# Moving the four steps of the chunked attention inside a head's order of work

**Profile.** One profiled execution on the slowest core, in us unless ns is written; L12 is line 12 of the kernel. 1 busy time (PEld: TensorE's weight loads), 2 busy tenths in 40 slices (PEclk: granted clock), 3 DMA queues, 4 the chain that ended last, 5 costly groups with the idle time before them and its releaser, 6 DMA issues.

```text
span 702.9 us, 11709 instructions
## 1 busy us (share of the span) xinstructions
PE 692.9 (99%) x3989; PEld 582.3 (83%) x3989; DVE 420.1 (60%) x922; ACT 311.8 (44%) x729; POOL 231.4 (33%) x204
## 2 busy tenths in 40 slices
PE   8999999999999999999999999999999999999996
PEld 8988888888888888888888888888888887888885
DVE  6786246766754666675466667635667786433332
ACT  7753444455543444564344556334454654122200
POOL 5723132144333214333331434233243543222310
PEclk9999999999999999999999999999999999999999
DMA  9921212020052101005211110421140285514210
GB/s 298 309 62 30 61 32 60 1 60 2 1 151 61 40 21 43 19 1 151 61 30 31 31 31 1 146 65 30 31 124 5 61 273 153 158 60 129 81 59 37
DMA packets 79158, 52.73 MB, mean 75 GB/s; under 512 B 36081, under 2 KB 71937, under 8 KB 79105
## 3 DMA queue, kind: packets, MB, share of 16 engines
q1 hardware_dynamic: 79104, 52.06, 25.8%
HBM read 43.14 MB, written 8.91 MB: 74 GB/s over the span
## 4 chain that ended last, share of the span: by engine, by line
PE 91%; DVE 6%; ACT 2%; issue 1%; DVEq 0%; POOL 0%; ACTq 0%; POOLq 0%
PE acc L1490 18%; PE acc L1491 17%; PE acc L1492 17%; PE score L1490 4%; PE score L1492 3%; PE score L1491 3%; PE trans L1492 3%; PE trans L1490 3%; PE trans L1491 3%; PE score L1684 2%; PE score L1686 2%; PE trans L1704 2%; PE mixo L1491 2%; DVE logits L1393 2%; PE mixo L1492 2%; PE mixo L1490 2%
## 5 line engine op out<-in xcount | busy, mean ns | idle before, releaser
L1490 PE MATMUL acc<-x_hi,w_hi 128*128 128x512 f32 x544 | 217.3, 400 | 0.2 <-DVE gates L1258 0.2
L1491 PE MATMUL acc<-x_lo,w_hi 128*128 128x512 f32 x544 | 212.8, 391 | 0.0
L1492 PE MATMUL acc<-x_hi,w_lo 128*128 128x512 f32 x544 | 212.5, 391 | 0.0
L926 POOL TENSOR_TENSOR w_lo<-w_raw,w_hi 128x512 fp32r<-128x512 f32 x66 | 85.0, 1308 | 175.4 <-ACT w_hi L604 156.6
L1492 PEld LDWEIGHTS acc<-x_hi,w_lo 128*128 128x128 f32 x544 | 102.1, 188 | 22.2
L1490 PEld LDWEIGHTS acc<-x_hi,w_hi 128*128 128x128 f32 x544 | 102.3, 188 | 20.6 <-issue 1.9
L1491 PEld LDWEIGHTS acc<-x_lo,w_hi 128*128 128x128 f32 x544 | 102.4, 188 | 17.9
L773 ACT ACTIVATE logits<-logits,stats_b 128x128 f32<-128x128 f32 (+7 forms) x64 | 49.2, 770 | 50.4 <-DVE stats_b L1287 50.4
L1279 DVE CUSTOM_DVE_ANT_0 logits<-score,b_bias 128x384 f32<-128x384 f32 (+5 forms) x96 | 50.0, 554 | 23.1 <-PE score L1686 22.6
L782 ACT ACTIVATE p_hi<-trans 128x512 fp32r<-128x512 f32 (+1 forms) x56 | 30.8, 565 | 63.4 <-PE trans L1704 42.1
L1306 DVE TENSOR_TENSOR p_lo<-trans,p_hi 128x512 fp32r<-128x512 f32 (+1 forms) x56 | 35.8, 651 | 33.6 <-ACT p_hi L782 33.2
(11 more groups left out here) (249 smaller groups left out, 1359.3 us busy)
## 6 DMA issues: line engine op xcount, KB each, us to landing
w_raw<-in_w_in SPq DMA_DIRECT2D x68, 256.0 KB, 3.4
mixed<-gates SPq DMA_DIRECT2D x9, 512.0 KB, 4.2
mix_raw<-mixed SPq DMA_DIRECT2D x8, 576.0 KB, 5.8
wo_raw<-in_w_out SPq DMA_DIRECT2D x8, 512.0 KB, 6.7
x_res<-in_x SPq DMA_DIRECT2D x8, 512.0 KB, 3.4
out_y<-y_row SPq DMA_DIRECT2D x16, 256.0 KB, 2.1
logits<-in_x SPq DMA_DIRECT2D x4, 512.0 KB, 7.9
wo_raw<-in_w_out SPq DMA_DIRECT2D x6, 256.0 KB, 5.9
```

Source lines behind the costliest of these rows:

```text
L926: last = pool.tensor_tensor(w_lo[:, slot, cols], w_raw[:, slot, cols], w_hi[:, slot, cols].bitcast(F32), ALU.subtract)
L1490: pe.matmul(out, a_hi, b_hi, start=start, stop=False, skip_group_check=True)
L1491: pe.matmul(out, a_hi, b_lo, start=False, stop=False, skip_group_check=True)
L1492: return pe.matmul(out, a_lo, b_hi, start=False, stop=stop, skip_group_check=True)
```

**Starting point.**

| what | before |
|---|---|
| time, median of 3 runs | 705.43 us (704.8 to 705.81) |
| the profiled execution: its time, its span | 704.69 us, 702.9 us |
| TensorE busy | 692.9 us, 99% of the span |
| VectorE, ScalarE, GpSimd busy | 60%, 44%, 33% |
| chain that ended last | TensorE 91%, VectorE 6%, ScalarE 2%, issue 1% |
| longest total wait of TensorE for another engine | 1.7 us |

**Reference program.**

```python
logits = einsum(qc, kb) * d ** -0.5 - slopes * dist        # "a_scores": 64 queries x 128 keys
m      = maximum(max(logits), sink)
p      = exp(logits - m)
probs  = p / (sum(p) + exp(sink - m))                      # "a_norm"
out    = einsum(probs, vb)                                 # "a_spread" (transpose), "a_mix" (product)
a_out * silu(ag)                                           # the gate
...
h = h + concat(a, b, m) @ w_out;  y = rmsnorm(h)
```

**Patch.** The table of steps gets a new order for group A's steps in every turn. Each a_scores of step m + 1 stands directly behind a_mix of step m, for m = 0, 1, 2; the a_spread and a_norm steps move to other places too. Nothing is added or left out, and no function changes.

```diff
     (4, 0, 2): [("b_combine", 4), ("a_scores", 0), ("b_combine", 5)],
     (4, 0, 3): [("a_norm", 0)],
+    (4, 1, 1): [("a_spread", 0)],
     (4, 1, 2): [("b_mix", 1, 1), ("b_spread", 2, 0), ("b_spread", 2, 1)],
-    (4, 1, 3): [("b_scores", 6, 0), ("b_spread", 2, 2), ("b_mix", 2, 0), ("b_mix", 2, 1), ("b_scores", 6, 1)],
-    (5, 0, 0): [("b_scores", 7, 0), ("a_spread", 0), ("b_scores", 7, 1)],
-    (5, 0, 1): [("a_scores", 1)],
+    (4, 1, 3): [("a_mix", 0), ("a_scores", 1), ("b_scores", 6, 0), ("b_spread", 2, 2), ("b_mix", 2, 0), ("b_mix", 2, 1), ("b_scores", 6, 1)],
+    (5, 0, 0): [("b_scores", 7, 0), ("b_scores", 7, 1)],
+    (5, 0, 1): [("a_norm", 1)],
     (5, 0, 2): [("b_combine", 6)],
     (5, 0, 3): [("b_combine", 7)],
-    (5, 1, 1): [("a_norm", 1), ("b_mix", 2, 2)],
-    (6, 0, 0): [("b_spread", 3, 0), ("b_spread", 3, 1), ("a_scores", 2), ("a_mix", 0), ("a_spread", 1), ("m_scores", 0), ("a_norm", 2)],
+    (5, 1, 1): [("b_mix", 2, 2), ("a_spread", 1)],
+    (5, 1, 3): [("a_mix", 1), ("a_scores", 2)],
+    (6, 0, 0): [("b_spread", 3, 0), ("b_spread", 3, 1), ("m_scores", 0), ("a_norm", 2)],
     (6, 0, 1): [("b_spread", 3, 2)],
...
-    (6, 1, 0): [("b_mix", 3, 2), ("m_spread", 0), ("b_mix", 3, 3), ("m_scores", 1), ("b_low", 0)],
-    (6, 1, 1): [("a_mix", 1), ("b_squares", 0), ("m_norm", 1), ("a_scores", 3), ("m_scores", 2), ("a_spread", 2)],
+    (6, 1, 0): [("b_mix", 3, 2), ("m_spread", 0), ("b_mix", 3, 3), ("m_scores", 1), ("a_spread", 2), ("b_low", 0)],
+    (6, 1, 1): [("b_squares", 0), ("m_norm", 1), ("a_mix", 2), ("a_scores", 3), ("m_scores", 2)],
     (6, 1, 2): [("a_norm", 3), ("m_spread", 1), ("m_norm", 2), ("m_mix", 0)],
     (7, 0, 0): [("m_scores", 3), ("b_fold", 1)],
-    (7, 0, 1): [("a_mix", 2), ("m_norm", 3), ("m_spread", 2)],
+    (7, 0, 1): [("m_norm", 3), ("a_spread", 3), ("m_spread", 2)],
...
-    (7, 1, 0): [("a_spread", 3), ("m_mix", 3), ("b_squares", 1)],
+    (7, 1, 0): [("a_mix", 3), ("b_squares", 1), ("m_mix", 3)],
...
-    (7, 1, 3): [("b_gate",), ("a_mix", 3)],
+    (7, 1, 3): [("b_gate",)],
```

More of the change, by code:

```diff
@@ L127 @@
     (7, 1, 2): [("mix_first", 1), ("wo_split", 2)],
-    (7, 1, 3): [("a_mix", 3), ("mix_rest", 0), ("mix_rest", 1), ("wo_split", 3), ("b_finish", 0), ("wo_split", 4),
+    (7, 1, 3): [("mix_rest", 0), ("mix_rest", 1), ("wo_split", 3), ("b_finish", 0), ("wo_split", 4),
                 ("b_finish", 1), ("wo_split", 5), ("wo_split", 6), ("b_gate",), ("wo_split", 7), ("mix_gates", 0),
```

**Effect.** The edit cost 5.2% of the run time.

The changed kernel takes 742.24 us (median of five runs, 740.58 to 743.02) against 705.43 us before: a ratio of 1.0522, 95% interval 1.051 to 1.0533. It is 36.8 us slower, and lies above the predicted range of 713 to 727 us.

A forecast was written before the change was run, and what follows sets the result against it. The prediction took TensorE, 99% busy, to bound the kernel: 705.4 us, less 1.6 for joints, plus 10.4 for the wait at a_spread(0), plus 5 to 8 for smaller waits, taken as 720 us, range 713 to 727.

The forecast's parts named there:

- the term for the waits behind the first one: Smaller waits of TensorE, as a_scores now precedes B's work in the in-order queues: 5 to 8 us in the sum.
- the price of a wait: Any new wait of TensorE was taken to go straight into the time; at a_spread(0), 2.6 us a turn counted as 10.4 us.
- the wait at a_spread(0): TensorE arrives at about 128.1 us, a_probs is ready at 130.67: about 2.6 us standing still each turn, 10.4 us.
- The mechanism of the first: At b_spread(3, 2): exponentials now come before ScalarE takes the b_spread(3) banks, so it waits for its bank, 1 us a turn.
- b_scores: B's scores of blocks 6 and 7 wait for score banks behind a_scores(1), about 0.8 us.
- the other joints perhaps 0.2 us: Remaining joints, not named one by one, among the smaller waits: perhaps 0.2 us.
- The forecast gain: Small-tile blocks fall from seven to five per turn, about 0.2 us per block: some 0.4 us a turn, 1.6 us at most.

**Why the prediction was right in kind and wrong in size.**

The forecast was 720 us, 14.6 us more than before; the measured time is 36.8 us more. Two steps of the sum failed: the term for the waits behind the first one (5 to 8 us, measured 15.6 us of idle time), and the price of a wait, which was taken as its idle time alone (between the profiled executions, 27.2 us more idle time came with 37.9 us more span).

**The main cause.** Group A's steps were put where TensorE reaches them before their data is ready, and TensorE has no slack: it was 99% busy before, so each wait lengthens the run. The largest single piece is a_spread(0), the transposes of group A's first step, which now wait for their probabilities. Moving that one step alone in the kernel before cost 15.8 us (705.35 to 721.11), of the 36.8 us that the whole change costs. Putting the second pair back behind B's transposes in the changed kernel gave 10.7 us back; keeping all pairs and moving three steps to where their data is nearly ready gave 24.2 us back.

**Right: the wait at a_spread(0).** The prediction set the time at which TensorE arrives against the time at which the probabilities are ready, and forecast 2.6 us of standing still in each turn, 10.4 us in all. The trace after shows 2.34 to 2.48 us in each, 9.8 in all. It also rightly said that the chain from scores to probabilities would not get shorter: 6.36 us after, 6.35 before.

**Wrong: the term for the smaller waits.** The prediction gave 5 to 8 us for all waits but the first. The trace shows 15.6 us idle in five of them: 6.6 at b_spread(3, 2) (transposes of group B), 3.3 at b_squares(0) (group B's sum of squares), 3.2 at a_mix(1), 2.5 at the two b_scores. The mechanism of the first was as forecast, group A's exponentials ahead of ScalarE's reading of the transpose banks, but it was put at 1 us a turn and measured 1.65: a weight split also stands between the two (163.69 to 164.73 us), and a_mix(1), itself waiting 0.76 us, holds up the a_scores(2) behind it. How much each adds was not measured. b_scores was forecast at 0.8 us a turn and idled 0.65. The other two are not named; at most they fall under "the other joints perhaps 0.2 us". b_squares(0) idled 0.8 us a turn. a_mix(1) idled 0.8 us: it needs a copy (157.76 us) that VectorE makes only after B's combine (156.23) and the copy of B's output (157.43). With a_mix(1) and a_scores(2) put back behind B's transposes both this wait and the one at b_spread(3, 2) were gone. Not seen either was m_mix(3), which the change puts behind a_mix(3) on the single mix bank: 1.9 us in all, by the distances of its starts.

**Missing: the clock.** The prediction counted a wait as its idle time and nothing more. Behind two of the four long waits the granted clock fell from full to half and matmuls started up to 0.42 us apart instead of 0.23, at 1.5 us each time. Filling the wait with nine useless matmuls kept the clock full and took 3.1 us off the changed kernel. With a_spread(0) moved alone the clock fell behind three of the four. The Trainium skill, in "TensorE: Matmul & The Clock Gate", Part 1, names two states of the gate that one will see, half and full; this case's trace agrees, with a granted clock of 0.50 in every whole microsecond of such a stretch and 1.00 outside.

**Missing: what a wait costs around its idle time.** These rows are the timeline of TensorE in the changed kernel, at one of the short waits, among matmuls that otherwise start 0.23 us apart:

```profile
411.95 0.40 PE L1688 MATMUL score<-k_lo,q_b 128*128 128x512 f32 x1
412.74 0.50 PE L1686 MATMUL score<-k_b,q_b 128*128 128x512 f32 x1 [0.39 <-DVE stats_b L1281]
413.08 0.40 PE L1688 MATMUL score<-k_lo,q_b 128*128 128x512 f32 x1
```

The two starts lie 0.79 us apart for 0.39 us of idle time: the last matmul is paid in full, 0.40 instead of 0.23. The one after the wait takes 0.34 to the next start, again 0.11 too many. So this wait costs about 0.28 us beside its idle time. Not every wait does: by the same count it is only 0.06 us at a_mix(1) (1.14 us from the matmul before it, for 0.76 us idle, where 0.32 is the rule). Of the 37.9 us between the two profiled spans 27.2 are idle time (37.2 against 10.0 us) and 3.1 the clock. Of the other 7.6 us m_mix(3) has 1.5; 6.1 are left, 0.25 us for each of 24 waits (six steps, four turns), an estimate from these rows that leaves out the scatter between executions. The clock and these 7.6 us are also why busy time grew by 10.7 us with the same 3989 matmuls. The Trainium skill, in "Perfetto Trace Analysis", section Identifying the Most-Contended Engine, calls the busy share of matmuls no good measure of how close the engine is to its limit, since matmuls are pipelined; this trace agrees, with 692.9 and 703.6 us busy for the same matmuls.

**The forecast gain was too large, by the rows.** The prediction gave 0.2 us for each of two small-tile blocks fewer per turn, 1.6 us in all. In a pair the joint does vanish: a_mix starts 0.62 us before a_scores and the next projection 0.60 us after (158.59, 159.21, 159.81), no more than each takes alone. But a block of transposes costs about 0.1 us on the way out as well, and with the a_spread steps standing elsewhere as many blocks of either kind end before full-size matmuls as did before. So only the way in, about 0.1 us, is saved twice a turn: 0.8 us in all by that count. No run measured it alone, and in no total can it be seen. The Trainium skill, in "TensorEngine Tiling (Array Packing)", section Key Properties, says that a change of tiling mode drains TensorE; 0.32 us instead of 0.23 to the start of an a_scores is what this trace shows of it.

**Open.** Which turns have the fall of the clock was not settled: waits of 2.47 us were followed by it in some turns and not in others. Neither b_squares(0) nor m_mix(3) was put back alone, so their shares are read from starts and waits, not from a run.

**What to carry to other kernels.**

When a step is moved on an engine that never waits, compare the time at which that engine will reach it with the time at which its last input is made, and go through every in-order queue that the move also reorders, since one list sets the order on all engines here. Price a wait of TensorE as its idle time, plus about a quarter of a microsecond for running empty and refilling (0.06 to 0.51 us here), plus 1.5 us where the clock falls behind it. Saving a joint of 0.1 us is worth a move only where the data is early by more than a few matmuls.

**What the runs showed of the hardware that was not expected.**

Behind an idle time of TensorE of 2.34 to 2.48 us the granted clock fell to half: behind two of four such waits in the changed kernel, behind three of four with a_spread(0) moved alone, and behind three of four in the profiled execution with the second pair put back. Behind the shorter waits in the turns of these executions, up to 1.69 us, it did not fall. Each fall cost 1.5 to 1.6 us and began about where the work resumed, or up to 1.4 us later. A spread between executions of one and the same kernel goes with it: with the second pair put back, two executions at a mean granted clock of 0.992 took 732.97 and 733.13 us, and two at 0.997 took 730.13 and 730.07. Three falls were seen in the profiled one of them (732.97 us); how many the others had is not known.
